# An encoder trunk of two layers on one core: three products of the norms' stages reordered and given other banks, and eight of 22 weight rests per MLP chunk formed by an adding transfer

## The chip, the cores and the metric

The kernel runs on one core of a Trainium2 chip. The metric is the device time of one execution in microseconds (us). TensorE (PE) multiplies, VectorE (DVE) and ScalarE (ACT) work on its results and prepare its operands, GpSimd (POOL) and SyncE (SP) issue transfers here. Each engine runs its own queue strictly in order and waits for the others on semaphores.

## What is computed

The input x is 512 tokens of 1024 features. All matrices are float32.

```python
def sqrelu_mlp(h, w_up, w_down):
    a = jax.nn.relu(h @ w_up)
    return (a * a) @ w_down

def reference(x, ...):
    for i in range(2):
        h = rmsnorm(x, norm_mix[i])
        x = x + (short_conv_mixer(h, ...) if i == 0 else neighborhood_attention_2d(h, ...))
        h = rmsnorm(x, norm_mlp[i])
        x = x + sqrelu_mlp(h, mlp_w_up[i], mlp_w_down[i])      # 1024 -> 4096 -> 1024
    return rmsnorm(x, norm_final)
```

## The kernel before

**Float32 in three products.** TensorE's fast operand type keeps fewer bits than float32. So each operand is split in a rounded part and its rest, and `three` (L426) issues high·high, high·rest and rest·high into one bank. Weights come in units of 128x1024 numbers. For unit w, ScalarE copies the source to the rounded form in slot w % 4 of `w_h` (`hi`, L695) as soon as unit w-4 has been multiplied; VectorE then subtracts it from the source into the same slot of `w_l` (`lo`, L886) and counts that in `w_split`. TensorE waits on `w_split`, and so do SP, which reloads a place of `raw` once its unit is split, and GpSimd.

**Second products.** The convolution's output matrix and each quarter (chunk) of an MLP's down matrix are applied by a Winograd form of the 2x2 block product. It has seven products, P1 to P7, of two weight units each (`second`, L455), which share partial sums in PSUM banks; P6 is added on top of P1, P3 on top of P5, and P7 and P4 on top of P6. `adds` counts the additions of banks into the residual `xs` (L949). The sums of weight blocks are formed in `big`; one of them, T4, by an adding transfer that GpSimd issues (`add_t4`, L346). There are nine such stages, numbered tc 0 to 8. After the stages 0, 4 and 8 (`ENDS`) a norm follows. Their products run in the order `LAST`, those of the other stages in `NORMAL`.

**Norms.** Norm 1 follows stage 0 (before MLP 0), norm 2 follows stage 4 (before the attention), norm 3 follows the attention's output matrix (before MLP 1), norm 4, the final one, follows stage 8. Each works in two halves of tokens: additions to `xs`, squares on ScalarE, the inverse root, two `normalised` (L982), TensorE transposes (L451), then the rounded part (L740) and the rest (L989) of the new activations. In the norms after stages 0, 4 and 8 the first half's norm is worked while P7 is multiplied; P4 has its own loop by token tile (L487), and between its two tiles stand the first half's transposes.

**MLPs.** A chunk has 22 weight units: 8 of the up matrix (units 0 to 7, 24 matrix multiplications of 512 columns each) and 14 of the second product (12 multiplications of 512 columns each). The first chunk of an MLP starts inside the norm before it: units 0, 1 and 2 on the first half of the tokens, then the transposes of the second half, unit 3 on the first half, then units 0 to 3 on the second half (L511 to L517).

**GpSimd's queue** is written out by hand (L393 to L422): T4's addition, four reloads of weight blocks, and behind them the gains of the next norm (`load_gain`, L341), whose wait is for all four `normalised` of the norm before.

Of the kernel before, what the change touches and what calls it, by code (L numbers as in the profile page):

```python
# [5 lines left out]
D = 1024  # L6
# [5 lines left out]
CHUNKS = 4  # L12
# [21 lines left out]
NORMAL = ("P1", "P2", "P6", "P5", "P7", "P3", "P4")  # L34
LAST = ("P1", "P2", "P6", "P5", "P3", "P7", "P4")
N_SECOND = 1 + 2 * CHUNKS
ENDS = (0, CHUNKS, 2 * CHUNKS)
STARTS = (0, 1, CHUNKS + 1)
FIRST_BANK = {"P1": 0, "P6": 0, "P7": 0, "P4": 0, "P5": 2, "P3": 2, "P2": 4}
TARGET = {"P1": (0, 0), "P2": (0, 0), "P6": (0, 1), "P5": (1, 1), "P7": (1, 1), "P3": (0, 1), "P4": (1, 0)}  # L40

# [41 lines left out]
def adds_before(tc):  # L83

    if tc == 0:
        return 0
    return 14 + 12 * (tc - 1) if tc <= CHUNKS else 14 + 12 * CHUNKS + 2 + 8 + 12 * (tc - 1 - CHUNKS)


ADDS_WO = 14 + 12 * CHUNKS + 2  # L90


def adds_after(tc, name):

    order = order_of(tc)
    n = sum(2 for p in order[:order.index(name) + 1] if p != "P2" or tc in ENDS)
    return adds_before(tc) + n


# [5 lines left out]
def encoder(nc, x, x_tok, wave, weights, blocks, small, gains, rpb, out):  # L105
# [3 lines left out]
    with ctx:  # L109
# [73 lines left out]
        def x_part(tc, pos, low):  # L183
            at = 2 * D * ((7 * tc + pos) % X_SLOTS) + (D if low else 0)
            return hx[:, at:at + D].rearrange("p (k t) -> p k t", k=4)
# [62 lines left out]
        w_hi = sem("w_hi")  # L248
        w_split = sem("w_split")
        unit_done = sem("unit_done")  # L250
        tile_done = sem("tile_done")
# [61 lines left out]

        X_COUNT = (4, 12, 15, 16, 17, 18, 19)

        block = ctx.enter_context(nc.Block())

        @block.sync
        def _(sp):
            sp.dma_start(par[:], small).then_inc(par_in, 16)  # L320
            for k in range(KT):
                sp.dma_start(xT[:, k, :], x[k]).then_inc(x_in[k], 16)
                sp.dma_start(raw_all[:, 4 * P * k:4 * P * (k + 1)], wave[k]).then_inc(first_in[k], 16)
            for r in range(4, len(UNIT_OF_RING)):
                sp.wait_ge(w_split, UNIT_OF_RING[r - 4] + 1)
                sp.dma_start(raw_all[:, D * (r % 4):D * (r % 4 + 1)], weights[r]).then_inc(raw_in[r % 4], 16)
                if r == 8:
                    sp.wait_ge(ssq_added, KT - 1)
                    for t in range(4):
                        sp.dma_start(xs[:, t, :], x_tok[t]).then_inc(xs_in, 16)  # L330
            for t in range(4):
                sp.wait_ge(out_ready, t + 1)
                sp.dma_start(out[t], xn[t]).then_inc(stored, 16)
            sp.wait_ge(stored, 16 * 4)

        @block.gpsimd
        def _(pool):
# [8 lines left out]
            def add_t4(tc):  # L346

                pool.wait_ge(t_sum, 3 * tc + 2)
                pool.wait_ge(w_split, second_first(tc) + 4)
                pool.dma_start(Y21, T2, accum_op=ALU.add).then_inc(t4_in, 16)  # L350

            def reload(tc):

                order = order_of(tc)
                for q, name in (((0, "P1"), (3, "P3"), (1, "P7"), (2, "P4")) if order is LAST else
                                ((0, "P1"), (1, "P7"), (3, "P3"), (2, "P4"))):
                    pool.wait_ge(w_split, product_end(tc, order.index(name)))
                    load_block(tc + 1, q)
# [36 lines left out]
            load_gain(2)  # L395
            for tc in range(1, CHUNKS + 1):
                add_t4(tc)
                if tc < CHUNKS:
                    reload(tc)

            load_gain(3)
            pool.wait_ge(w_split, second_first(CHUNKS) + 14)
            pool.memset(v_shift[3][HD:P, :], 0.0).then_inc(shift_zero, 1)
# [14 lines left out]
            load_gain(4)  # L418
            for tc in range(CHUNKS + 1, N_SECOND):
                add_t4(tc)  # L420
                if tc < N_SECOND - 1:
                    reload(tc)  # L422

        @block.tensor
        def _(pe):
# [6 lines left out]
            def unit(w, b, half=None, ready=None):  # L432

                wh, wl = first_form(wh_all, w), first_form(wl_all, w)
                cols = slice(0, SEQ) if half is None else slice(256 * half, 256 * half + 256)
                pe.wait_ge(w_split, w + 1)
                for k in range(KT):
# [17 lines left out]
            def second(tc):  # L455

                order = order_of(tc)
                for pos, name in enumerate(order):
                    w = second_first(tc) + 2 * pos
                    b = FIRST_BANK[name]  # L460
                    if name == "P1":
# [13 lines left out]
                    if name == "P4":  # L475
                        pe.wait_ge(adds, adds_after(tc, "P7"))
                    fresh = name in ("P1", "P5") or (name == "P2" and tc in STARTS)
                    xh, xl = x_part(tc, pos, False), x_part(tc, pos, True)
# [6 lines left out]
                    if pos > 0:  # L485
                        pe.wait_ge(x_lo, 19 * tc + X_COUNT[pos])
                    if name == "P4" and tc in ENDS:  # L487
                        pe.wait_ge(w_split, w + 2)
                        for k in range(4):
# [8 lines left out]
                    for k in range(4):  # L498
                        if k % 2 == 0:
                            pe.wait_ge(w_split, w + k // 2 + 1)  # L500
# [22 lines left out]
            def values_unit(w, tiles, banks, ready):  # L523

                wh, wl = second_form(wh_all, w), second_form(wl_all, w)
                pe.wait_ge(w_split, w + 1)
                i = (w - W_V) % 4
# [56 lines left out]
            def o_step(i, j, t):  # L584

                w, k, b = W_WO + i, 2 * i + j, WO_BANKS[0][t]
                wh, wl = second_form(wh_all, w), second_form(wl_all, w)
                pe.wait_ge(w_split, w + 1)
                pe.wait_ge(hh_ready, k + 1)
# [85 lines left out]
            for half in range(2):  # L675
                for i in range(4):
                    w = W_WO + 4 + i
                    wh, wl = second_form(wh_all, w), second_form(wl_all, w)
                    pe.wait_ge(w_split, w + 1)
                    for a in range(2):  # L680
# [13 lines left out]
        def _(act):  # L694
            def hi(w):  # L695
# [5 lines left out]
                act.wait_ge(unit_done, w - 3)  # L701
                nc.scalar.activation(wh_all[:, w % SLOTS, :], src, ACT.Copy).then_inc(w_hi, 1)  # L702

            def x_first(tc, m):
# [6 lines left out]
            def x_sums(tc, k):  # L711

                act.wait_ge(s_ready, 4 * tc + k + 1)
                if tc and k == 0:
                    act.wait_ge(unit_done, product_end(tc - 1, 6))
                nc.scalar.activation(x_part(tc, 2, False)[:, k, :], S2[:, k, :], ACT.Copy).then_inc(x_hi, 1)
                nc.scalar.activation(x_part(tc, 3, False)[:, k, :], S1[:, k, :], ACT.Copy).then_inc(x_hi, 1)

            def x_rest(tc, pos):

                src = {"P7": hraw[:, 0:4, 256:512], "P3": hraw[:, 4:8, 0:256], "P4": hraw[:, 4:8, 256:512]}[order_of(tc)[pos]]
                act.wait_ge(unit_done, product_end(tc, pos - 4))
                nc.scalar.activation(x_part(tc, pos, False), src, ACT.Copy).then_inc(x_hi, 1)
# [20 lines left out]
            def second(tc):  # L744
                first, order, n = second_first(tc), order_of(tc), {0: 1, CHUNKS: 2, 2 * CHUNKS: 4}.get(tc)
                for pos in range(7):
                    for u in range(2):
# [3 lines left out]
                        if (pos, u) == (0, 0):  # L751
                            x_sums(tc, 3)
                    if pos < 3:
                        x_rest(tc, pos + 4)
                    if n is not None and pos == 4:
                        act.wait_ge(sqa_zero, 1)
# [3 lines left out]
                    if n is not None and pos == 5:  # L760
                        root(n, 0)
                        act.wait_ge(adds, adds_after(tc, "P7"))
                        squares(n, 2, 1)
# [114 lines left out]
        def _(dve):  # L878
# [7 lines left out]
            def lo(w):  # L886

                if w >= W_END:
                    return
# [15 lines left out]
            def x_sums(tc, k):  # L905
                count = 7 + 3 * k if k < 3 else 15
                rest(tc, 2, slice(k, k + 1), S2[:, k:k + 1, :], count)
                rest(tc, 3, slice(k, k + 1), S1[:, k:k + 1, :], count + 1)

# [15 lines left out]
            def x_rest(tc, pos):  # L925
                src = {"P7": hraw[:, 0:4, 256:512], "P3": hraw[:, 4:8, 0:256], "P4": hraw[:, 4:8, 256:512]}[order_of(tc)[pos]]
                if pos == 4:
                    dve.wait_ge(s_ready, 4 * tc + 4)
                rest(tc, pos, slice(0, 4), src, X_COUNT[pos])

# [20 lines left out]
            def evict(tc, pos):  # L951
# [3 lines left out]
                dve.wait_ge(unit_done, product_end(tc, pos))  # L955
                half, f = TARGET[name]
                for t in range(2):
                    add(adds_after(tc, name) - 2 + t, 2 * half + t, f, FIRST_BANK[name] + t)

# [33 lines left out]
            def second(tc):  # L993
                first, order, n = second_first(tc), order_of(tc), {0: 1, CHUNKS: 2, 2 * CHUNKS: 4}.get(tc)
                signal = out_ready if n == 4 else xn_ready
                for pos in range(7):
                    for u in range(2):
# [11 lines left out]
                    if 1 <= pos < 4:  # L1009
                        x_rest(tc, pos + 3)  # L1010
                if n is None:
# [273 lines left out]
```

## Time and profile before

| | |
|---|---|
| median of 3 runs | 1110.87 us (1110.78 to 1112.46) |
| profiled execution | 1112.61 us, span 1110.8 us |
| TensorE busy | 1078.5 us, 97% of the span |
| VectorE busy | 725.4 us, 65% |
| ScalarE busy | 496.9 us, 45% |
| GpSimd busy | 82.8 us, 7% |
| mean granted TensorE clock | 0.989 of full |

The span runs from the first to the last instruction on the core. Matrix multiplications are pipelined, so their durations overlap: what counts is the distance from one start to the next. The granted clock is 1.00 at 2.4 GHz and 0.50 at 1.2 GHz.

### The profile page before, as it was taken

What the parts mean: (1) busy time and instruction counts of PE and PEld (TensorE: products, weight loads), DVE (VectorE), ACT (ScalarE), POOL (GpSimd) and SP (SyncE); (2) the same over time, 40 slices, a digit from 0 to 9 for tenths busy, and PEclk for the clock granted to TensorE, in tenths of its full rate; (3) what the DMA queues carried; (4) which work ended last, traced back from release to release, by engine and by line L of the source; (5) the groups of instructions that cost most, each with busy time, mean ns of one, the idle gap of its engine ahead of it and who ended that gap; (6) DMA issues with size and microseconds to landing.
All of it is one profiled execution on the core that took longest, in us unless ns stands there. A gap on an engine that the chain in (4) does not pass through costs nothing.

```text
span 1110.8 us, 13510 instructions
## 1 busy us (share of the span) xinstructions
PE 1078.5 (97%) x5224; PEld 890.9 (80%) x5224; DVE 725.4 (65%) x1190; ACT 496.9 (45%) x808; POOL 82.8 (7%) x146
## 2 busy tenths in 40 slices
PE   9999997999999999997999999999999999999995
PEld 8888876988888888885887777779988888888874
DVE  5886785676576577576525656636675675685684
ACT  6132254554463464463434444325563464453452
POOL 3470000000000000000020000000000000000000
PEclk9999998999999999998999999999999999999997
DMA  7993243325325334211244323153235235234011
GB/s 236 397 354 99 72 114 113 114 59 188 111 66 177 102 76 171 95 39 38 96 146 161 106 97 103 58 216 106 77 76 190 76 82 185 75 106 159 1 39 76
DMA packets 32959, 134.76 MB, mean 121 GB/s; under 512 B 5312, under 2 KB 5440, under 8 KB 27136
## 3 DMA queue, kind: packets, MB, share of 16 engines
q0 software_dynamic: 12592, 64.65, 18.7%
q1 hardware_dynamic: 20304, 69.25, 18.3%
q8 instruction: 42, 0.69, 0.3%
q14 instruction: 21, 0.17, 0.0%
HBM read 115.37 MB, written 10.48 MB: 113 GB/s over the span
## 4 chain that ended last, share of the span: by engine, by line
PE 84%; DVE 6%; ACT 4%; issue 2%; DMA 2%; SPq 1%; POOL 0%; DVEq 0%; POOLq 0%; ACTq 0%
PE bank L428 27%; PE bank L429 26%; PE bank L430 26%; ACT big L841 2%; PE bank L580 2%; DMA raw<-weights 2%; DVE big L1154 1%; DVE big L1173 1%; PE bank L451 1%; DVE xs L949 1%; PE bank L562 1%; DVE w_l L893 1%; SPq L330 1%; DMA big<-bias_tiles 1%; DVE big L982 0%
## 5 line engine op out<-in xcount | busy, mean ns | idle before, releaser
L428 PE MATMUL bank<-a_h,w_h 128*128 128x512 f32 (+1 forms) x896 | 337.8, 377 | 0.4 <-DVE w_l L893 0.4
L430 PE MATMUL bank<-a_h,w_l 128*128 128x512 f32 (+1 forms) x896 | 335.2, 374 | 0.0
L429 PE MATMUL bank<-a_l,w_h 128*128 128x512 f32 (+1 forms) x896 | 335.2, 374 | 0.0
L428 PE MATMUL bank<-w_h,hx 128*128 128x512 f32 x568 | 225.8, 397 | 19.1 <-DVE xs L949 19.1
L429 PE MATMUL bank<-w_l,hx 128*128 128x512 f32 x568 | 223.7, 394 | 0.0
L430 PE MATMUL bank<-w_h,hx 128*128 128x512 f32 x568 | 223.5, 393 | 0.0
L702 ACT ACTIVATE w_h<-raw 128x1024 fp32r<-128x1024 f32 x115 | 121.2, 1057 | 181.2 <-PE bank L430 149.4
L893 DVE TENSOR_TENSOR w_l<-raw,w_h 128x1024 fp32r<-128x1024 f32 x115 | 139.5, 1221 | 95.3 <-PE bank L430 63.1
L428 PEld LDWEIGHTS bank<-a_h,w_h 128*128 128x128 f32 x896 | 168.8, 188 | 32.9 <-issue 3.5
L430 PEld LDWEIGHTS bank<-a_h,w_l 128*128 128x128 f32 x896 | 168.8, 188 | 30.5
L429 PEld LDWEIGHTS bank<-a_l,w_h 128*128 128x128 f32 x896 | 168.9, 189 | 29.6 <-issue 0.2
L702 ACT ACTIVATE w_h<-big 128x1024 fp32r<-128x1024 f32 x126 | 133.3, 1058 | 121.8 <-PE bank L430 121.8
L893 DVE TENSOR_TENSOR w_l<-big,w_h 128x1024 fp32r<-128x1024 f32 x126 | 151.6, 1219 | 24.4 <-PE bank L430 24.4
L428 PEld LDWEIGHTS bank<-w_h,hx 128*128 128x128 f32 x568 | 108.3, 191 | 44.6 <-DVE xs L949 21.6
L949 DVE TENSOR_TENSOR xs<-bank,xs 128x512 f32<-128x512 f32 x122 | 78.7, 685 | 85.3 <-PE bank L430 85.3
L430 PEld LDWEIGHTS bank<-w_h,hx 128*128 128x128 f32 x568 | 108.3, 191 | 23.1
L429 PEld LDWEIGHTS bank<-w_l,hx 128*128 128x128 f32 x568 | 108.5, 191 | 22.3
L784 ACT ACTIVATE big<-bank 128x512 f32<-128x512 f32 x64 | 38.4, 601 | 173.3 <-PE bank L430 173.3
L898 DVE TENSOR_TENSOR hx<-big,hx 128x256 fp32r<-128x256 f32 (+1 forms) x171 | 90.5, 547 | 20.5 <-ACT hx L709 19.7
L350 POOL DMA_DIRECT2D big<-big x9 | 8.1, 904 | 494.2 <-DVE w_l L893 494.2
L841 ACT ACTIVATE big<-big,stat 128x184 f32<-128x184 f32 (+1 forms) x64 | 29.8, 466 | 31.1 <-DVE stat L1161 31.1
L787 ACT ACTIVATE big<-big 128x512 f32<-128x512 f32 x64 | 39.6, 619 | 0.0
(110 smaller groups left out, 799.0 us busy)
## 6 DMA issues: line engine op xcount, KB each, us to landing
raw<-weights SPq DMA_DIRECT2D x116, 512.0 KB, 3.5
big<-blocks POOLq DMA_DIRECT2D x36, 1024.0 KB, 5.2
big<-big POOLq DMA_DIRECT2D x9, 1024.0 KB, 8.0
bias_tiles<-big POOLq DMA_DIRECT2D x8, 624.0 KB, 9.0
big<-bias_tiles POOLq DMA_DIRECT2D x8, 624.0 KB, 4.0
bias_tiles<-bias_rows POOLq DMA_DIRECT2D x48, 64.0 KB, 12.1
big<-x SPq DMA_DIRECT2D x8, 256.0 KB, 5.1
raw<-wave SPq DMA_DIRECT2D x8, 256.0 KB, 5.3
```

The costliest lines, as they stand in the source:

```text
L330: sp.dma_start(xs[:, t, :], x_tok[t]).then_inc(xs_in, 16)
L428: nc.tensor.matmul(dst, sh, mh, start=start, stop=False, skip_group_check=again)
L429: nc.tensor.matmul(dst, sh, ml, start=False, stop=False, skip_group_check=again)
L430: return nc.tensor.matmul(dst, sl, mh, start=False, stop=stop, skip_group_check=again)
L580: last = nc.tensor.matmul(attn_out[rows, P * b:P * b + P], V_AT[b][c][keys, feats], probT[half][keys, at:at + P], start=c == 0, stop=c == 1)
L702: nc.scalar.activation(wh_all[:, w % SLOTS, :], src, ACT.Copy).then_inc(w_hi, 1)
L784: nc.scalar.activation(hraw[:, m, :], bank[up_bank(n, c, m)][:], ACT.Relu).then_inc(relu_done, 1)
L787: nc.scalar.activation(hraw[:, m, :], hraw[:, m, :], ACT.Square).then_inc(h_ready, 1)
L841: last = nc.scalar.activation(t, t, ACT.Exp, bias=stat[:, half, 1, q:q + 1], accum_out=stat[:, half, 2, q:q + 1])
L893: nc.vector.tensor_tensor(wl_all[:, s, :], src, wh_all[:, s, :].bitcast(f32), ALU.subtract).then_inc(w_split, 1)
L898: nc.vector.tensor_tensor(x_part(tc, pos, True)[:, ks, :], src, x_part(tc, pos, False)[:, ks, :].bitcast(f32), ALU.subtract).then_inc(x_lo, 1)
L949: nc.vector.tensor_tensor(xs[:, t, cols], bank[b][:], xs[:, t, cols], ALU.add).then_inc(adds, 1)
```

## The change

Three things are changed at once. (1) In the stages 0, 4 and 8 the order becomes P1, P2, P5, P6, P3, P7, P4, so P6 stands between P5 and P3, which share banks 2 and 3. The operand places of P5 and P6 are tied to their names. The operand of P4 is prepared one product later on ScalarE and VectorE. (2) In the same stages P4 no longer continues the sums of P7 in banks 0 and 1 but starts fresh in banks 2 and 3. It waits for P3's additions instead of P7's, and P7's banks are added to both of their targets, which makes four additions instead of two. (3) In every MLP chunk the rests of units 2 to 9 (six up units and both units of P1) are no longer VectorE's: ScalarE writes the negated rounded form into `w_l`, and GpSimd issues a transfer that adds the source to it. Whoever waited for such a unit's split waits for that transfer's semaphore.

```diff
-LAST = ("P1", "P2", "P6", "P5", "P3", "P7", "P4")
+LAST = ("P1", "P2", "P5", "P6", "P3", "P7", "P4")
...
+def first_bank(tc, name):
+    return 2 if name == "P4" and tc in ENDS else FIRST_BANK[name]
...
+def by_transfer(w):
+    for first in (W_MLP0, W_MLP1):
+        if first <= w < first + 22 * CHUNKS:
+            return 2 <= (w - first) % 22 < 10
+    return False
+
+def place(w):
+    if by_transfer(w):
+        return sum(1 for v in range(w + 1) if by_transfer(v) and v % SLOTS == w % SLOTS)
+    return sum(1 for v in range(w + 1) if not by_transfer(v))
...
+        def split(w):
+            return (rest_in[w % SLOTS], 16 * place(w)) if by_transfer(w) else (w_split, place(w))
...                                             # SP, GpSimd and PE
-                sp.wait_ge(w_split, UNIT_OF_RING[r - 4] + 1)
+                sp.wait_ge(*split(UNIT_OF_RING[r - 4]))
...
+            def rests(tc):
+                for w in range(second_first(tc) - 8, second_first(tc) + 14):
+                    if by_transfer(w):
+                        pool.wait_ge(w_neg, sum(1 for v in range(w + 1) if by_transfer(v)))
+                        pool.dma_start(wl_all[:, w % SLOTS, :], source(w)[0], accum_op=ALU.add
+                                       ).then_inc(rest_in[w % SLOTS], 16)
...
             reload(0)
             load_gain(2)
             for tc in range(1, CHUNKS + 1):
+                rests(tc)
                 add_t4(tc)
...
             load_gain(4)
             for tc in range(CHUNKS + 1, N_SECOND):
+                rests(tc)
                 add_t4(tc)
...
-                pe.wait_ge(w_split, w + 1)
+                pe.wait_ge(*split(w))
...
                     if name == "P4":
-                        pe.wait_ge(adds, adds_after(tc, "P7"))
-                    fresh = name in ("P1", "P5") or (name == "P2" and tc in STARTS)
+                        pe.wait_ge(adds, adds_after(tc, "P3" if tc in ENDS else "P7"))
+                    fresh = (name in ("P1", "P5") or (name == "P2" and tc in STARTS) or
+                             (name == "P4" and tc in ENDS))
...                                             # ScalarE, in hi(w)
                 nc.scalar.activation(wh_all[:, w % SLOTS, :], src, ACT.Copy).then_inc(w_hi, 1)
+                if by_transfer(w):
+                    nc.scalar.activation(wl_all[:, w % SLOTS, :], src, ACT.Copy, scale=-1.0).then_inc(w_neg, 1)
...
-                    if pos < 3:
+                    if pos < 2:
                         x_rest(tc, pos + 4)
+                    if pos == pos_of(tc, "P6"):
+                        x_rest(tc, 6)
...
-                        act.wait_ge(adds, adds_after(tc, "P7"))
+                        act.wait_ge(adds, adds_after(tc, "P7") - 2)
...                                             # VectorE
-                if w >= W_END:
+                if w >= W_END or by_transfer(w):
                     return
...
+                both = name == "P7" and tc in ENDS
                 for t in range(2):
-                    add(adds_after(tc, name) - 2 + t, 2 * half + t, f, FIRST_BANK[name] + t)
+                    add(adds_after(tc, name) - (4 if both else 2) + t, 2 * half + t, f, FIRST_BANK[name] + t)
+                if both:
+                    for t in range(2):
+                        add(adds_after(tc, name) - 2 + t, 2 + t, 0, FIRST_BANK[name] + t)
...
-                add(at, 2, 0, 0)
+                add(at, 2, 0, 2)
...
-                add(at + 1, 3, 0, 1)
+                add(at + 1, 3, 0, 3)
```

## Rows read from the trace of the kernel before

**Rows 1.** The page: busy time, share of the span and instructions, two engines.
```profile
PE 1078.5 (97%) x5224; PEld 890.9 (80%) x5224; DVE 725.4 (65%) x1190; ACT 496.9 (45%) x808; POOL 82.8 (7%) x146
```
**Rows 2.** Waits, whole span: who waited for whom, total us, times, longest.
```profile
PE bank L428 <- DVE xs L949: 19.1, 6, 5.8
...
PE bank L428 <- DVE w_l L893: 0.4, 1, 0.4
```
**Rows 3.** Timeline of TensorE at norm 1: start, us, idle before and its releaser.
```profile
163.31 0.50 PE L428 MATMUL bank<-w_h,hx 128*128 128x512 f32 x1 [1.38 <-DVE xs L949]
...
174.10 0.39 PE L430 MATMUL bank<-w_h,hx 128*128 128x512 f32 x1
180.29 0.80 PE L428 MATMUL bank<-w_h,hx 128*128 128x512 f32 x1 [5.80 <-DVE xs L949]
...
189.76 0.28 PE L428 MATMUL bank<-a_h,w_h 128*128 128x256 f32 x1
...
198.40 1.91 PE L451 MATMUL bank<-ident,big 128*128 128x128 f32 x16
```
**Rows 4.** Timeline of VectorE at norm 1.
```profile
176.56 2.48 DVE L982 SCALAR_TENSOR_TENSOR big<-xs,nrm,gb 128x1024 f32<-128x1024 f32 x2
178.95 1.28 DVE L949 TENSOR_TENSOR xs<-bank,xs 128x512 f32<-128x512 f32 x2
180.15 2.35 DVE L893 TENSOR_TENSOR w_l<-raw,w_h 128x1024 fp32r<-128x1024 f32 x2
...
187.17 2.48 DVE L989 TENSOR_TENSOR a_l<-bank,a_h 128x512 fp32r<-128x512 f32 x4 [1.03 <-ACT a_h L740]
189.96 0.69 DVE L949 TENSOR_TENSOR xs<-bank,xs 128x512 f32<-128x512 f32 x1 [0.31 <-PE bank L430]
...
194.95 2.48 DVE L982 SCALAR_TENSOR_TENSOR big<-xs,nrm,gb 128x1024 f32<-128x1024 f32 x2
```
**Rows 5.** Timeline of ScalarE at norm 1.
```profile
174.59 1.06 ACT L702 ACTIVATE w_h<-raw 128x1024 fp32r<-128x1024 f32 x1 [0.97 <-PE bank L430]
...
190.69 0.63 ACT L729 ACTIVATE big<-xs 128x512 f32<-128x512 f32 x1 [1.48 <-DVE xs L949]
...
193.93 0.20 ACT L735 ACTIVATE nrm<-nrm 128x2 f32<-128x2 f32 x1 [1.57 <-DVE nrm L971]
```
**Rows 6.** Windows: stretch, length, busy of five engines, granted clock, DMA share, GB/s.
```profile
180.30:185.00 4.70, 4.70 (x11) 3.71 (x12) 2.20 (x2) 1.31 (x4) 0.00 (x0) 0.52 0.48 153
185.00:190.00 5.00, 5.00 (x33) 4.38 (x32) 3.21 (x6) 2.67 (x6) 0.00 (x0) 1.00 0.18 66
...
1065.00:1067.00 2.00, 2.00 (x11) 1.65 (x10) 1.04 (x2) 0.36 (x1) 0.00 (x0) 1.00 0.97 197
```
**Rows 7.** Timeline of VectorE, then TensorE, at norm 4.
```profile
1088.56 0.16 DVE L970 TENSOR_TENSOR nrm<-sqa 128x2 f32<-128x2 f32 x1
...
1102.25 0.69 DVE L949 TENSOR_TENSOR xs<-bank,xs 128x512 f32<-128x512 f32 x1 [2.32 <-PE bank L430]
...
1093.72 0.80 PE L428 MATMUL bank<-w_h,hx 128*128 128x512 f32 x1 [3.36 <-DVE xs L949]
```
**Rows 8.** Timeline of GpSimd: the gains after norms 1 and 3.
```profile
197.73 0.54 POOL L344 DMA_DIRECT2D gb<-gains  x1 [24.25 <-DVE big L982]
...
773.76 0.54 POOL L344 DMA_DIRECT2D gb<-gains  x1 [37.97 <-DVE big L982]
```
**Rows 9.** DMA issues: KB each, median us to landing; last, T4's addition alone.
```profile
raw<-weights SPq DMA_DIRECT2D x116, 512.0 KB, 3.5
...
big<-big POOLq DMA_DIRECT2D x9, 1024.0 KB, 8.0
...
big<-big POOLq DMA_DIRECT2D x1, 1024.0 KB, 7.0
```
**Rows 10.** Timeline of TensorE at norm 3, then of ScalarE in a later chunk.
```profile
773.16 1.91 PE L451 MATMUL bank<-ident,big 128*128 128x128 f32 x16
...
271.95 1.06 ACT L702 ACTIVATE w_h<-raw 128x1024 fp32r<-128x1024 f32 x1 [1.66 <-PE bank L430]
```

More of the change, by code:

```diff
@@ L39 @@
 FIRST_BANK = {"P1": 0, "P6": 0, "P7": 0, "P4": 0, "P5": 2, "P3": 2, "P2": 4}
+X_SLOT_OF = {"P1": 0, "P2": 1, "P6": 2, "P5": 3}
 TARGET = {"P1": (0, 0), "P2": (0, 0), "P6": (0, 1), "P5": (1, 1), "P7": (1, 1), "P3": (0, 1), "P4": (1, 0)}
@@ L86, in adds_before, with x_index @@
         return 0
-    return 14 + 12 * (tc - 1) if tc <= CHUNKS else 14 + 12 * CHUNKS + 2 + 8 + 12 * (tc - 1 - CHUNKS)
-ADDS_WO = 14 + 12 * CHUNKS + 2
+    return 16 + 12 * (tc - 1) if tc <= CHUNKS else 16 + 12 * CHUNKS + 4 + 8 + 12 * (tc - 1 - CHUNKS)
+ADDS_WO = 16 + 12 * CHUNKS + 4
 def adds_after(tc, name):
     order = order_of(tc)
-    n = sum(2 for p in order[:order.index(name) + 1] if p != "P2" or tc in ENDS)
+    done = order[:order.index(name) + 1]
+    n = sum(2 for p in done if p != "P2" or tc in ENDS) + (2 if tc in ENDS and "P7" in done else 0)
     return adds_before(tc) + n
+def first_bank(tc, name):
+    return 2 if name == "P4" and tc in ENDS else FIRST_BANK[name]
+def x_index(tc, pos):
+    return X_SLOT_OF.get(order_of(tc)[pos], pos)
+def by_transfer(w):
[7 more added lines that the diff above has]
+    return sum(1 for v in range(w + 1) if not by_transfer(v))
 def product_end(tc, pos):
@@ L183, in x_part @@
         def x_part(tc, pos, low):
-            at = 2 * D * ((7 * tc + pos) % X_SLOTS) + (D if low else 0)
+            at = 2 * D * ((7 * tc + x_index(tc, pos)) % X_SLOTS) + (D if low else 0)
             return hx[:, at:at + D].rearrange("p (k t) -> p k t", k=4)
@@ L249, in encoder @@
         w_split = sem("w_split")
+        w_neg = sem("w_neg")
+        rest_in = [sem(f"rest_in{s}") for s in range(SLOTS)]
         unit_done = sem("unit_done")
@@ L312, in source, with x_count, pos_of @@
             return Y_SOURCE[name][:, D * u:D * (u + 1)], *there
-        X_COUNT = (4, 12, 15, 16, 17, 18, 19)
+        def split(w):
+            return (rest_in[w % SLOTS], 16 * place(w)) if by_transfer(w) else (w_split, place(w))
+        def x_count(tc, pos):
+            return {"P1": 4, "P2": 12, "P6": 15, "P5": 16}.get(order_of(tc)[pos], 13 + pos)
+        def pos_of(tc, name):
+            return order_of(tc).index(name)
         block = ctx.enter_context(nc.Block())
@@ L348, in add_t4 @@
                 pool.wait_ge(t_sum, 3 * tc + 2)
-                pool.wait_ge(w_split, second_first(tc) + 4)
+                pool.wait_ge(*split(second_first(tc) + 3))
                 pool.dma_start(Y21, T2, accum_op=ALU.add).then_inc(t4_in, 16)
+            def rests(tc):
[4 more added lines that the diff above has]
+                                       ).then_inc(rest_in[w % SLOTS], 16)
             def reload(tc):
@@ L356, in reload @@
                                 ((0, "P1"), (1, "P7"), (3, "P3"), (2, "P4"))):
-                    pool.wait_ge(w_split, product_end(tc, order.index(name)))
+                    for u in range(2):
+                        pool.wait_ge(*split(product_end(tc, order.index(name)) - 2 + u))
                     load_block(tc + 1, q)
@@ L401, in _ @@
             load_gain(3)
-            pool.wait_ge(w_split, second_first(CHUNKS) + 14)
+            pool.wait_ge(*split(second_first(CHUNKS) + 13))
             pool.memset(v_shift[3][HD:P, :], 0.0).then_inc(shift_zero, 1)
@@ L459, in second @@
                     w = second_first(tc) + 2 * pos
-                    b = FIRST_BANK[name]
+                    b = first_bank(tc, name)
                     if name == "P1":
@@ L485, in second @@
                     if pos > 0:
-                        pe.wait_ge(x_lo, 19 * tc + X_COUNT[pos])
+                        pe.wait_ge(x_lo, 19 * tc + x_count(tc, pos))
                     if name == "P4" and tc in ENDS:
-                        pe.wait_ge(w_split, w + 2)
+                        pe.wait_ge(*split(w + 1))
                         for k in range(4):
@@ L499, in second @@
                         if k % 2 == 0:
-                            pe.wait_ge(w_split, w + k // 2 + 1)
+                            pe.wait_ge(*split(w + k // 2))
                         if pos == 0:
@@ L525, in values_unit @@
                 wh, wl = second_form(wh_all, w), second_form(wl_all, w)
-                pe.wait_ge(w_split, w + 1)
+                pe.wait_ge(*split(w))
                 i = (w - W_V) % 4
@@ L587, in o_step @@
                 wh, wl = second_form(wh_all, w), second_form(wl_all, w)
-                pe.wait_ge(w_split, w + 1)
+                pe.wait_ge(*split(w))
                 pe.wait_ge(hh_ready, k + 1)
@@ L678, in _ @@
                     wh, wl = second_form(wh_all, w), second_form(wl_all, w)
-                    pe.wait_ge(w_split, w + 1)
+                    pe.wait_ge(*split(w))
                     for a in range(2):
@@ L715, in x_sums @@
                     act.wait_ge(unit_done, product_end(tc - 1, 6))
-                nc.scalar.activation(x_part(tc, 2, False)[:, k, :], S2[:, k, :], ACT.Copy).then_inc(x_hi, 1)
-                nc.scalar.activation(x_part(tc, 3, False)[:, k, :], S1[:, k, :], ACT.Copy).then_inc(x_hi, 1)
+                nc.scalar.activation(x_part(tc, pos_of(tc, "P6"), False)[:, k, :], S2[:, k, :], ACT.Copy).then_inc(x_hi, 1)
+                nc.scalar.activation(x_part(tc, pos_of(tc, "P5"), False)[:, k, :], S1[:, k, :], ACT.Copy).then_inc(x_hi, 1)
             def x_rest(tc, pos):
                 src = {"P7": hraw[:, 0:4, 256:512], "P3": hraw[:, 4:8, 0:256], "P4": hraw[:, 4:8, 256:512]}[order_of(tc)[pos]]
-                act.wait_ge(unit_done, product_end(tc, pos - 4))
+                before = ("P1", "P2", "P6")[pos - 4]
+                act.wait_ge(unit_done, product_end(tc, pos_of(tc, before)))
                 nc.scalar.activation(x_part(tc, pos, False), src, ACT.Copy).then_inc(x_hi, 1)
@@ L906, in x_sums @@
                 count = 7 + 3 * k if k < 3 else 15
-                rest(tc, 2, slice(k, k + 1), S2[:, k:k + 1, :], count)
-                rest(tc, 3, slice(k, k + 1), S1[:, k:k + 1, :], count + 1)
+                rest(tc, pos_of(tc, "P6"), slice(k, k + 1), S2[:, k:k + 1, :], count)
+                rest(tc, pos_of(tc, "P5"), slice(k, k + 1), S1[:, k:k + 1, :], count + 1)
             def sums_of_x(tc, m):
@@ L928, in x_rest @@
                     dve.wait_ge(s_ready, 4 * tc + 4)
-                rest(tc, pos, slice(0, 4), src, X_COUNT[pos])
+                rest(tc, pos, slice(0, 4), src, x_count(tc, pos))
             def sums_of_y(tc, i):
@@ L1008, in second @@
                             normalised(n, 1, signal)
-                    if 1 <= pos < 4:
+                    if 1 <= pos < 3:
                         x_rest(tc, pos + 3)
+                    if pos == pos_of(tc, "P6") + 1:
+                        x_rest(tc, 6)
                 if n is None:
```

## The prediction

> **What bounds the kernel now.** The page comes first: TensorE is busy for 1078.5 of 1110.8 us, VectorE for 725.4, ScalarE for 496.9 [rows 1]. So VectorE's and ScalarE's work counts only where TensorE waits for it. The table of waits says where: TensorE waits 19.1 us in six waits for additions to `xs` (L949), and 0.4 us in all for a weight's rest [rows 2]. The reader is to see that the rests which part 3 takes from VectorE are practically never what TensorE waits for: the chance of a gain from them is 0.4 us. The timeline places the six waits at norms 1, 2 and 4, two each. At norm 1 they are 1.38 us before P3, which needs P5's additions, and 5.80 us before P4, which needs P7's [rows 3]. Norm 2 repeats the pair; norm 4 has 1.38 and 3.36 us [rows 7]; together 2 x 7.18 + 4.74 = 19.1. After the long wait the granted clock is 0.52 for 4.7 us, so P4's first matmuls start every 0.43 us instead of 0.227 [rows 6], which costs another 2.2 us or so.
>
> **Part 1, the order.** With P6 (5.4 us) between P5 and P3 the 1.38 us go, at norms 1, 2 and 4. The operand of P4 is prepared a product later, by two instructions (1.05 and 1.22 us) that are still finished more than one product before P4. All times below are therefore 1.38 us earlier than before, and P7 ends at E = 174.33 - 1.38 = 172.95 (174.10 plus one distance of 0.227) [rows 3].
>
> **Part 2, P4's own banks, at norm 1.** The first half's norm still hangs on P7's end through ScalarE's queue (its copy at 174.59 waits for P7, the root stands behind it) [rows 5], so the two `normalised` end 4.70 us after E (176.56 + 2.48) [rows 4], at 177.65. P4's first tile now runs at once, E to 175.65 (12 x 0.227). The transposes follow the normalised tiles and end near 178.5, P4's second tile at 181.2. VectorE decides from there: four additions, 2.5 (twice the 1.28 for two, less overlap), end 180.1; two rests, 2.3, end 182.4; P4's first addition, 0.6, 183.0; the first of four rests of activations, 0.6, 183.6 [rows 4]. TensorE starts unit 0 there, with 2.4 us of new idle before it, instead of at 189.76 [rows 3]. At norm 2 this is the whole story: 6.2 us gained, and the second half shifts with it, since its norm (6.8 us from the last addition's end, 190.65, to 197.43) starts as much earlier. Gain at norm 2: 6.2 us, 2.2 less if the new idle stretches throw the clock to half.
>
> **Norm 4** is the tail of the kernel. Here P4's operand rest (1.1 us net) now lies between P3's additions and the norm, so the norm starts at 1088.56 - 1.38 + 1.1 = 1088.3 and its `normalised` end 0.3 us earlier, at 1092.1 [rows 7]. Four additions, 2.5, and P4's two, 1.2, end at 1095.8; P4 itself ends at 1094.3 and is hidden. Before, the last addition ended at 1102.94 [rows 7]. All behind it is unchanged. Gain: 7.1 us.
>
> **Part 3, where it does not show.** In a chunk that has another before it, unit 2's rounded copy starts at 271.95 and lasts 1.06 [rows 10], the negation ends at 274.1, and GpSimd is free by then. TensorE needs unit 2 at 285.5. The transfer may take 11 us. ScalarE's iteration of an up unit grows from 3.4 to about 4.4 us and stays under the unit's 5.44 (24 x 0.227). Units 3 to 9 have 5 us of slack or more beyond a 5 us landing. The 1.2 us per unit that VectorE saves buy nothing, since it was not waited for.
>
> **Part 3, where it shows: units 2 at norms 1 and 3.** TensorE multiplies unit 2 on the first half of the tokens before the second half's transposes. GpSimd's queue now holds unit 2's transfer behind `load_gain`, and this waits for all four `normalised`: at norm 1 it went out at 197.73, 0.30 us after the last ended (194.95 + 2.48) [rows 4, 8]. The transfer can't be issued before 0.54 us after that. Step by step at norm 1: the four activation rests end at 185.4, the last addition at 186.0, its squares 186.8, the rounded copy of unit 2 187.8, the negation 188.8 (new, ahead of the root in ScalarE's queue), the root 189.0; from the root's start to the `normalised` it was 1.02 us (193.93 to 194.95), so they end at 192.4 [rows 4, 5]; the gains go out at 192.65, unit 2's transfer at 193.2.
>
> *How long it takes* no row shows: 512 KB, adding. The last megabyte of T4, with nothing beside it, landed in 7.0 us and moved 197 GB/s at a DMA share of 0.97, so its data took 5.3 us and 1.7 are fixed [rows 6, 9]; half the size gives 4.35 us. Bounds: 3.5 us, a plain 512 KB; 8.0, the median of the full megabyte beside other loads [rows 9]. I take 5.2, as the gains' 512 KB go out 0.54 us ahead in the same queue. By the Trainium skill (DMA: Bandwidth & Descriptors, Anatomy of one DMA) a transfer costs about 2.0 us plus its bytes at 436 GB/s, estimated 3.2 us here; the trace's T4 at 197 GB/s speaks against using that for an adding transfer, and with it the sum below would be 4 us lower.
>
> So unit 2 starts at 198.4. TensorE got there at 183.6 + 5.7 = 189.3 and has idled for 9 us; unit 2 then runs at half clock, 5.0 us (distances twice 0.12) instead of 2.87 (a third of 189.76 to 198.40) [rows 3], as after the 5.80 us wait [rows 6]. It ends at 203.4; before, at 198.40. Norm 1 loses 5.0 us, its gains counted in.
>
> At norm 3, where parts 1 and 2 change nothing, the second half's norm is about 0.6 us earlier (two rests fewer on VectorE, two negations more on ScalarE). The gains go out at 773.76 - 0.6 = 773.15 [rows 8], unit 2's transfer at 773.7, it lands at 778.9, the unit ends at 783.9 against 773.16 [rows 10]. Loss: 10.7 us.
>
> Unit 4 of these chunks is the next that could be late (free 6.0 us after the transposes, its transfer issued at 8.6, landed at 13.8, needed at 14.4): nothing, or 3 us each if it takes 8.
>
> **The sum.** -6.2 (norm 2) -7.1 (norm 4) +5.0 (norm 1) +10.7 (norm 3) = +2.4 us. The profiled execution took 1112.61 us, 1.8 around its span of 1110.8; by it the time is 1115.0. It lies at the upper end of the three runs, so I put the sum on their median: 1110.87 + 2.4 = 1113.3 us.
>
> **Rivals.**
> *A, the other side: unit 2 comes early enough or the clock recovers at once.* Each us of landing counts twice, and so does the half clock. With 3.5 us and no slow stretch the sum is 2.4 - 2 x 1.7 - 2 x 2.1 = -5.2: 1105.7 us. It is faster at all once landing plus clock loss are under 6.1 us, against my 5.2 + 2.1. For it: the isolated T4 scaled gives 4.35. Against: a clock of 0.52 after a wait of 5.80 us and also after 3.36.
> *B, the new short waits cost the clock.* Between P7 and unit 0 TensorE now has waits of 0.7, 0.3 and 2.4 us with transposes between. If that brings the half clock, norm 2 loses 2.2 us (at norm 1 the wait for unit 2 hides it), and with a slow landing of 6.5 us the sum is 2.4 + 2.2 + 2.6 = +7.2: 1118.1. Against it, the transposes before P4's second tile fall in the stretch from 185 to 190, and its clock is 1.00 [rows 6]. The Trainium skill says (TensorE: Matmul & The Clock Gate, Part 1 and the notes on transposes) that transposes don't count as activity; by that rule this case is likelier.
> *C, the transfers pile up inside the chunks.* Their data take 2.7 us each by T4's rate, a unit's load 1.5 or so, per 5.44 us of TensorE: they fit. If adding into the rounded type runs at half of T4's rate, they need 6.8 and fall behind by 1.4 us per unit, 8 units in 8 chunks less 5 us of slack: some +50, 1160. No row shows such a transfer, none speaks for it.
> *D, GpSimd's order does not delay unit 2* would need `load_gain` to pass early; the row at 197.73 excludes it.
>
> **How the numbers follow.** Forecast 0.57 (from -1 to +6 around the sum), A 0.25, B 0.14, C 0.04. The range leaves out C and the ends of A and B: 1105.5 to 1119.5. A measurement of this kernel tells 0.2% from nothing, 2.2 us. Slower by more: 0.33 of the forecast's 0.57, all of B and C: 0.51. Within: 0.17 of the forecast, 0.05 of A: 0.22. Faster: 0.07 and 0.20: 0.27.
>
> **What would show it.** The waits of TensorE for L949 fall from 19.1 us to under 1 at P3 and P4; instead it waits for the unit 2 transfer twice, 8 to 10 us, at the first chunk of each MLP, ended by a DMA into `w_l`, each followed by a clock near 0.5. GpSimd's first adding transfer of a chunk at norms 1 and 3 stands directly behind the gains. The tail after P7 is 7 us shorter. No wait stands at unit 2 of the other six chunks. The forecast is wrong if unit 2's transfer goes out before the gains, if it lands in under 4 us, or if TensorE waits for rests inside the chunks.

## The result, and the profile after

The changed kernel takes 1119.93 us, the median of 3 runs (1118.5 to 1120.27), against 1110.87 before: a ratio of 1.0073 with a 95% interval of 1.0053 to 1.0093. It is slower by 9.1 us. The forecast was slower by 2.4 us, 1113.3, with a range to 1119.5; the way was right, the size was not, and the median lies 0.4 us above the range. All medians below are of the fast runs: one run of "transfers first" (1202.42 us) and one of "the gains behind" (2189.9 us) stood far apart from the others of the same kernel and are left out.

The page and the waits of TensorE after the change, to be held against [rows 1, 2]:

```profile
PE 1079.5 (97%) x5224; PEld 893.7 (80%) x5224; DVE 653.9 (59%) x1132; ACT 556.6 (50%) x872; POOL 138.8 (12%) x210
```
```profile
PE bank L477 <- DMA w_l<-raw: 17.6, 2, 9.6
PE bank L477 <- DVE a_l L1048: 4.8, 2, 2.7
...
PE bank L500 <- DVE big L1041: 1.6, 2, 0.9
```

The 19.1 us that TensorE waited for additions to `xs` are gone. In their place stand two waits for a transfer into `w_l`, 17.6 us together, and 6.4 us of short waits. VectorE is relieved of 71 us, and the kernel is slower all the same. TensorE's timeline at norm 1, norm 2 and norm 3 shows where the waits stand [rows 3]:

```profile
175.87 2.29 PE L500 MATMUL bank<-ident,big 128*128 128x128 f32 x16 [0.69 <-DVE big L1041]
...
183.02 0.36 PE L477 MATMUL bank<-a_h,w_h 128*128 128x256 f32 x1 [2.10 <-DVE a_l L1048]
...
198.52 0.58 PE L477 MATMUL bank<-a_h,w_h 128*128 128x256 f32 x1 [8.02 <-DMA w_l<-raw]
...
530.88 0.47 PE L477 MATMUL bank<-w_h,a_h 128*128 128x512 f32 x1 [2.69 <-DVE a_l L1048]
...
781.64 0.58 PE L477 MATMUL bank<-a_h,w_h 128*128 128x256 f32 x1 [9.61 <-DMA w_l<-raw]
786.92 2.34 PE L500 MATMUL bank<-ident,big 128*128 128x128 f32 x16
```

The reader is to see that unit 0 starts 6.7 us earlier than before (183.02 against 189.76), and that unit 2 then waits 8.02 us. GpSimd's queue shows why: the gains first, unit 2's transfer directly behind, at norm 1 and at norm 3 [rows 8].

```profile
191.61 0.54 POOL L382 DMA_DIRECT2D gb<-gains  x1 [18.76 <-DVE big L1041]
192.14 1.86 POOL L395 DMA_DIRECT2D w_l<-raw  x2
...
774.69 0.54 POOL L382 DMA_DIRECT2D gb<-gains  x1 [37.21 <-DVE big L1041]
775.22 1.84 POOL L395 DMA_DIRECT2D w_l<-raw  x2
```

The clock after each new wait, as windows (stretch, length, busy of five engines, granted clock, DMA share, GB/s) [rows 6]:

```profile
183.00:190.50 7.50, 7.48 (x48) 7.29 (x48) 4.92 (x12) 4.64 (x8) 0.00 (x0) 0.77 0.27 88
198.50:203.80 5.30, 5.28 (x24) 5.28 (x25) 0.00 (x0) 0.00 (x0) 0.00 (x0) 0.50 0.84 244
530.90:536.00 5.10, 5.10 (x15) 4.01 (x16) 3.10 (x6) 1.87 (x5) 0.00 (x0) 0.67 0.25 88
781.70:786.90 5.20, 5.20 (x24) 5.20 (x25) 0.00 (x0) 0.00 (x0) 0.00 (x0) 0.50 0.79 241
```

A budget by stage comes from the starts of TensorE's groups in the two timelines. "Norm 1" and "norm 2" run from P1's first matmul to the transposes of the norm's second half, "norm 3" from the first half's transposes to the second's, "norm 4" from P1 of stage 8 to the end. In us:

| stage | forecast | changed kernel | 1 and 2 alone | 3 alone | transfers first |
|---|---|---|---|---|---|
| norm 1 (before: 58.39) | +5.0 | +5.75 | -4.82 | +10.2 | -0.2 |
| norm 2 (57.99) | -6.2 | -3.88 | -4.13 | -0.2 | -3.9 |
| norm 3 (13.21) | +10.7 | +12.08 | 0.0 | +11.9 | +0.4 |
| norm 4 (54.89) | -7.1 | -7.56 | -7.56 | -1.1 | -7.6 |
| the chunks between (2 x 266.59) | 0 | 0.0 | 0.0 | 0.0 | 0.0 |

From unit 4 of each MLP's first chunk to P1 of its last, TensorE takes to 0.01 us what it took before. The start of the kernel and the first units behind norms 1 and 3 add 0.2 us together (the start alone varies by up to 1.4 us between the profiled executions of this study), so the span grows by 6.6, from 1110.8 to 1117.4. The profiled execution grows by 7.7 (1120.27 against 1112.61): the time around its span is 2.9 us, against 1.8 before. The median of before happened to lie 1.7 us under its profiled execution, that of after 0.3. Hence 9.1.

### The profile page after: what moved, and what is told of

It is laid out like the page before. It is cut to its first block, busy times and chain, and to the rows that moved or that the text cites. A ratio compares the mean times of both kernels' runs of the same rounds, so it can differ in the third digit from the quotient of the medians.

```text
span 1117.4 us, 13592 instructions
## 1 busy us (share of the span) xinstructions
PE 1079.5 (97%) x5224; PEld 893.7 (80%) x5224; DVE 653.9 (59%) x1132; ACT 556.6 (50%) x872; POOL 138.8 (12%) x210
## 4 chain that ended last, share of the span: by engine, by line
PE 83%; DVE 8%; ACT 4%; issue 3%; DMA 2%; POOL 0%; DVEq 0%; SPq 0%; ACTq 0%
PE bank L477 27%; PE bank L478 26%; PE bank L479 26%; ACT big L896 2%; PE bank L630 2%; DVE w_l L948 1%; DVE big L1215 1%; DVE big L1234 1%; DMA w_l<-raw 1%; DVE big L1041 1%; DVE xs L1004 1%; PE bank L612 1%; PE bank L500 1%; DMA big<-bias_tiles 1%; ACT w_h L752 0%
## 5 line engine op out<-in xcount | busy, mean ns | idle before, releaser
L477 PE MATMUL bank<-a_h,w_h 128*128 128x512 f32 (+1 forms) x896 | 340.6, 380 | 20.1 <-DMA w_l<-raw 17.6
L477 PE MATMUL bank<-w_h,hx 128*128 128x512 f32 x568 | 221.8, 391 | 0.0
L479 PE MATMUL bank<-w_h,hx 128*128 128x512 f32 x568 | 221.1, 389 | 0.0
L479 PEld LDWEIGHTS bank<-a_h,w_l 128*128 128x128 f32 x896 | 171.7, 192 | 30.3
L948 DVE TENSOR_TENSOR w_l<-big,w_h 128x1024 fp32r<-128x1024 f32 x110 | 131.9, 1217 | 6.3 <-PE bank L479 6.3
L477 PEld LDWEIGHTS bank<-w_h,hx 128*128 128x128 f32 x568 | 106.6, 188 | 22.5 <-issue 0.7
L479 PEld LDWEIGHTS bank<-w_h,hx 128*128 128x128 f32 x568 | 106.6, 188 | 22.3
L1004 DVE TENSOR_TENSOR xs<-bank,xs 128x512 f32<-128x512 f32 x128 | 82.0, 685 | 69.2 <-PE bank L479 69.2
L948 DVE TENSOR_TENSOR w_l<-raw,w_h 128x1024 fp32r<-128x1024 f32 x67 | 80.9, 1219 | 30.1 <-ACT w_h L752 29.8
L395 POOL DMA_DIRECT2D w_l<-raw x48 | 42.0, 890 | 214.6 <-ACT w_l L754 214.6
L971 DVE TENSOR_TENSOR big<-big 128x256 f32<-128x256 f32 x36 | 15.3, 425 | 86.3 <-ACT big L842 86.3
L754 ACT ACTIVATE w_l<-raw 128x1024 fp32r<-128x1024 f32 x48 | 50.2, 1046 | 0.0
```

What stands on the lines that cost most here:

```text
L395: pool.dma_start(wl_all[:, w % SLOTS, :], source(w)[0], accum_op=ALU.add).then_inc(rest_in[w % SLOTS], 16)
L477: nc.tensor.matmul(dst, sh, mh, start=start, stop=False, skip_group_check=again)
L479: return nc.tensor.matmul(dst, sl, mh, start=False, stop=stop, skip_group_check=again)
L754: nc.scalar.activation(wl_all[:, w % SLOTS, :], src, ACT.Copy, scale=-1.0).then_inc(w_neg, 1)
L948: nc.vector.tensor_tensor(wl_all[:, s, :], src, wh_all[:, s, :].bitcast(f32), ALU.subtract).then_inc(w_split, 1)
L1004: nc.vector.tensor_tensor(xs[:, t, cols], bank[b][:], xs[:, t, cols], ALU.add).then_inc(adds, 1)
```

## The experiments

**Parts 1 and 2 alone.** The same kernel without transfers.

```diff
-            return 2 <= (w - first) % 22 < 10
+            return False
```

> Parts 1 and 2 alone, no transfers. Theory (the whole loss is unit 2's late transfer at norms 1 and 3): norms 1 and 2 each give 3.9 us, what norm 2 gave in the changed kernel, norm 4 gives 7.6, norm 3 nothing: -15.4 us against before, about 1095.5 us. Rival 1 (the reordering itself costs at norm 1 too, through its new short waits and the half clock): norm 1 gives under 2 us, 1098 or more. Rival 2 (64 transfers cost time all over the kernel, also outside the span): the gain is larger than 17 us, below 1094.

Measured: 1095.4 us (1094.93 to 1095.98), a ratio of 0.9856 (0.984 to 0.9873). That is the theory's number. Norm 1 gives 4.8 us, more than norm 2 in the changed kernel (3.9), so rival 1 falls, and the gain stays under 17 us, so rival 2 falls.

**Part 3 alone.** The kernel before with `by_transfer`, `place`, `split`, `rests` and the negation added, in the order and banks of before.

> Part 3 alone, order and banks as before. Theory: at norm 1 the gains go out near 197.2, unit 2's transfer at 197.75, it lands 6.4 us later (as in the changed kernel) and the unit runs at half clock for 5.3 us, ending at 209.4 instead of 198.4: +11.0; norm 3 +12.5; all chunks unchanged: +23.5 us, 1134.4 us. Rival 2: the other chunks grow as well, each by some tenths of a us or more, above 1136. Rival 3 (parts 1 and 2 gave little and part 3 costs only what the changed kernel lost): about 1120 to 1125.

Measured: 1133.54 us (1132.17 to 1134.01), 1.0199 (1.0184 to 1.0214), against 1134.4 expected. Its span grew by 21.0 us: 22.1 at norms 1 and 3, less 1.3 at norms 2 and 4; TensorE waits for the transfer twice, 17.7 us, as in the changed kernel. The two halves of the change are thus -15.4 and +22.7 us on their own medians (1110.8 in this comparison).

**Transfers first.** The changed kernel, but GpSimd issues those of units 2 and 3 of the two first chunks ahead of the gains.

```diff
             reload(0)
+            rests(1, 1)                # units 2 and 3 only
             load_gain(2)
...
+            rests(CHUNKS + 1, 1)
             load_gain(4)
```

> The changed kernel with the transfers of units 2 and 3 of the two first chunks ahead of the gains in GpSimd's queue. Theory (the wait is made by the queue, load_gain being ahead): at norm 3 the transfer goes out near 764 and is there before TensorE: all 12 us come back; at norm 1 it goes out near 188.0, when ScalarE's negation ends, lands near 193, and the wait falls from 8.0 to 2 or 3 us: 8 us back. About 1099.5 us. Rival 4 (the transfer itself is what is slow, not its place in the queue): the landing gets longer than 8 us and less than half of this comes back, above 1109.

Measured: 1101.33 us, 0.9909 (0.9893 to 0.9926): 18.6 us less than the changed kernel, about 2 less than expected. The order in one queue is the cause, and rival 4 falls. Norm 3 gives back 11.7 us and norm 1 6.0, where 8 were expected; the transfer at norm 3 took 8.0 us to land, but it went out 11 us earlier, counted from the first half's transposes, and nothing waited for it. What stays is a 3.02 us wait at norm 1, where ScalarE's negation is what comes last:

```profile
188.70 0.90 POOL L395 DMA_DIRECT2D w_l<-raw  x1 [15.37 <-ACT w_l L756]
190.69 0.89 POOL L395 DMA_DIRECT2D w_l<-raw  x1 [1.09 <-ACT w_l L756]
192.24 0.56 POOL L382 DMA_DIRECT2D gb<-gains  x1 [0.66 <-DVE big L1043]
```
```profile
193.99 0.39 PE L479 MATMUL bank<-a_h,w_h 128*128 128x256 f32 x1 [3.02 <-DMA w_l<-raw]
```

The rows are GpSimd's and TensorE's timelines. The transfer landed 5.25 us after its issue here.

**Units 2 and 3 of the first chunks on VectorE**, 60 transfers left.

```diff
-            return 2 <= (w - first) % 22 < 10
+            return 2 <= (w - first) % 22 < 10 and w - first > 3
```

> The changed kernel with units 2 and 3 of the two first chunks back on VectorE; 60 of 64 transfers stay. Theory: nothing waits for those 60, so it is as fast as parts 1 and 2 alone, 1095.5 us, within 1 us of that kernel. Rival 2 (the transfers cost time all over, or outside the span, where the changed kernel's profiled execution has 2.9 us against 1.8): 1 us or more slower than parts 1 and 2 alone.

Measured: 1092.88 us (1092.17 to 1094.45), 0.9837 (0.9822 to 0.9852). So four of the 64 transfers make the whole loss of part 3. And it is 2.5 us faster than parts 1 and 2 alone, which neither theory had. In the profiled executions the chunks are equal to 0.01 us and 1.65 us of the difference stand at norm 2, with the same waits; the mean clock is 0.997 against 0.994. The windows after the wait of 2.1 us at norm 1 and around that of 2.7 us at norm 2 are of one execution; the clock fell after the first and not after the second:

```profile
183.00:188.00 5.00, 5.00 (x31) 5.00 (x31) 2.96 (x7) 2.01 (x5) 0.00 (x0) 0.67 0.22 85
...
516.00:521.00 5.00, 2.29 (x11) 1.68 (x10) 4.67 (x7) 1.95 (x5) 0.00 (x0) 1.00 0.62 210
```

So the question became what the clock does there.

**The gains behind the transfers**, with the same wait ahead of both.

```diff
             reload(0)
+            pool.wait_ge(xn_ready, 4)
+            rests(1, 1)
             load_gain(2)
...                                             # the same with (xn_ready, 12) ahead of load_gain(4)
```

> The changed kernel with the same wait for all four normalised tiles, but the gains' transfer behind those of units 2 and 3 instead of ahead. Theory (the gains' 512 KB ahead lengthen the landing, 6.4 us in the changed kernel against 5.2 with the queue empty): the transfer goes out 0.54 us earlier and lands 1.2 us faster, at norms 1 and 3: 3.4 us less than the changed kernel, about 1116.5 us. Rival 5 (unit 3's transfer right behind, or the adding itself, sets the landing): only the 0.54 us twice, 1118.8 us.

Measured: 1113.04 us, 1.0018 (1.0009 to 1.0028), 6.9 us less than the changed kernel, twice the theory's 3.4. At norm 1:

```profile
191.40 1.82 POOL L395 DMA_DIRECT2D w_l<-raw  x2 [18.77 <-DVE big L1045]
192.52 1.26 POOL L382 DMA_DIRECT2D gb<-gains  x1
```
```profile
196.11 0.58 PE L481 MATMUL bank<-a_h,w_h 128*128 128x256 f32 x1 [7.32 <-DMA w_l<-raw]
```

From issue to TensorE's start it is 4.7 us here and 5.15 at norm 3, against 6.38 (192.14 to 198.52) and 6.42 in the changed kernel. Unit 3's transfer is right behind in both, so it is the gains ahead that cost 1.3 to 1.7 us; that and the earlier issue (0.54 us at each norm) make 4.0 us. Most of the rest is the clock: it came back inside unit 2, which took 4.4 and 4.5 us instead of 5.3. And these runs have 1.8 us around their spans, not 2.9. Rival 5 (1118.8) falls.

**The short waits filled.** Parts 1 and 2 alone, with matmuls of constants that nothing reads.

```diff
                         last.then_inc(tile_done, 1)
                         if tc < N_SECOND - 1:
+                            for _ in range(3):
+                                nc.tensor.matmul(bank[4][:, 0:P], ones[:], ident[:], start=True, stop=True)
...
                         last.then_inc(unit_done, 2)
+                        if tc < N_SECOND - 1:
+                            pe.wait_ge(adds, adds_after(tc, "P7"))
+                            for _ in range(9):
+                                nc.tensor.matmul(bank[0][:, 0:P], ones[:], ident[:], start=True, stop=True)
```

> Parts 1 and 2 alone, plus 3 matmuls of constants before the first half's transposes and 9 before the first unit, at norms 1 and 2, whose results nothing reads; they fill TensorE's new waits of 0.7 and 2.1 to 2.7 us. Theory (those waits bring the half clock, as the granted clock of 0.72 at norm 1 and the 1.7 us at norm 2 say): norm 1 becomes 1.6 and norm 2 1.7 us shorter, clock 0.998 or more: 1092.1 us. Rival 6 (the clock falls for another reason, or the fill delays the unit): 1095 or more.

Measured: 1092.46 us (1092.35 to 1093.65), against 1095.4 without the filling in the comparison before (where the kernel before took 1110.8 us, here 1111.47). Norm 1 is 1.5 us shorter (52.07 against 53.57), norm 2 1.6 (52.24 against 53.86; the kernel with 60 transfers, whose clock did not fall at norm 2, had 52.21 there). The granted clock stays at 1.00 through both norms; behind norm 2's wait:

```profile
520.00:527.00 7.00, 7.00 (x36) 5.85 (x35) 5.29 (x10) 2.39 (x5) 0.40 (x1) 1.00 0.24 76
```

So the half clock after the short waits is a real term, some 3 us in the kernel of parts 1 and 2.

**The order alone**, P4 on P7's banks as before.

> Part 1 alone (P6 between P5 and P3), banks and additions as before, no transfers. Theory: 1.38 us at norms 1 and 2; at norm 4 only 0.3, because P4's operand rest now lies ahead of the norm on VectorE: -3.1 us, 1107.7 us. Rival 7 (1.38 three times): 1106.7.

Measured: 1108.16 us (1107.1 to 1109.43) against 1111.47, 0.997 (0.996 to 0.998): -3.3 us. The interval holds both the theory's -3.1 and the rival's -4.1; what speaks against three times 1.38 is the profiled execution, where norm 4 gives only 0.56 us. Norm 1 gives 0.93 and norm 2 2.05. P4 starts 1.67 us earlier at both, but at norm 1 6.2 us of what follows run at half clock instead of 4.6, and at norm 2 3.9 instead of 4.8. So the right total is in part luck.

**The banks alone**, in the order of before.

> Part 2 alone (P4 in its own banks, four additions after P7), order as before, no transfers. Theory: norm 1 gives 3.4 us (4.8 less 1.38), norm 2 2.8, norm 4 7.3: -13.5 us, 1097.3 us. Rival 8 (the two parts only work together, P4 being held by P3's additions or P5's wait): under 8 us.

Measured: 1099.15 us (1096.98 to 1101.08), 0.9889 (0.9872 to 0.9906): -12.3 us. This is 1.2 us short of the theory's -13.5, and not by its terms: in the profiled execution, the fastest of the four and the one without the fall of the clock, norms 1, 2 and 4 give 4.7, 4.1 and 6.4 us, against 3.4, 2.8 and 7.3. Rival 8 falls. Part 2 is most of the gain of 15.4 us, part 1 the other 3. The wide spread goes with the clock: the spans and mean clocks of the four runs are 1094.8 at 0.998, 1096.1 and 1097.6 at 0.996, and 1098.9 at 0.995. The profiled execution is the one at 0.998. Its clock is 1.00 in the 8.2 us behind norm 2's wait of 2.7 us (521.3 to 529.5); in that of parts 1 and 2 alone it is 0.64 in the 4.7 us behind the same wait (519.3 to 524.0).

**Three kernels on one chip, five rounds.** The filled kernel again, the filled kernel with the 60 transfers, and a version with the norm's chain shortened.

> The filled kernel again, on the chip of the two others, as their measure: 1092.4 us as before, within 1 us.

> The filled kernel (parts 1 and 2 and 12 filling matmuls at norms 1 and 2) plus the 60 transfers for which nothing waits. Theory: the 2.5 us by which 60 transfers seemed faster than none were the clock after the short waits, so with the waits filled both kernels are equal within 0.7 us, 1092.2. Rival 10 (relieving VectorE of 60 rests does give time): 1.5 us or more faster than the filled kernel without transfers.

Measured: 1093.07 us (1092.77 to 1093.56) and 1092.83 (1092.47 to 1093.54). They are equal within their spread. With the clock out of the way 60 transfers give nothing that shows, though VectorE's busy time falls from 728.0 to 658.1 us:

```profile
PE 1075.5 (99%) x5272; PEld 891.2 (82%) x5272; DVE 728.0 (67%) x1196; ACT 496.8 (46%) x808; POOL 82.7 (8%) x146
```
```profile
PE 1076.3 (99%) x5272; PEld 892.1 (82%) x5272; DVE 658.1 (60%) x1136; ACT 553.1 (51%) x868; POOL 134.8 (12%) x206
```

These are the page's busy times, first without the transfers, then with them.

The version with the shorter chain, against parts 1 and 2 with the three filling matmuls ahead of the transposes:

```diff
-                        lo(first + 2 * pos + u + 3)
+                        if n is None or (pos, u) != (5, 1):
+                            lo(first + 2 * pos + u + 3)
...
                         if (pos, u) == (5, 0) and n is not None:
+                            lo(first + 14)             # while VectorE waits for the root
                             inverse_rms(n, 0)
...
-                lo(first + 15)
                 dve.wait_ge(tile_done, 1 if tc == 0 else 2 if tc == CHUNKS else 4)
                 add(at, 2, 0, 2)
                 if n < 4:
                     a_rest(n, 0)
+                lo(first + 15)
...
                     squares(n, 2 + t, 0)
-                hi(first + 16)
+                    if t == 0:
+                        hi(first + 16)
                 root(n, 1)
```

> Parts 1 and 2, the 3 filling matmuls before the transposes, and the norm's chain shortened on VectorE and ScalarE: the rest of unit 0 is formed while VectorE waits for the root, that of unit 1 after the activations' first rests, and ScalarE rounds unit 2 between two squares instead of ahead of the root. Theory (VectorE's queue between P7 and unit 0 sets norms 1 and 2): unit 0 starts 2.3 us earlier, the second half's norm ends 2.9 us earlier, each of the two norms gives 2.7 us against the filled kernel: about 1087 us. Rival 9 (the chain through ScalarE or TensorE's own work is next late at once): 1090 or more.

Measured: 1088.81 us (1088.37 to 1089.26), 0.979 (0.9777 to 0.9803), 4.3 us under the filled kernel, of 5.4 expected, and so between the theory's 1087 and rival 9's 1090. Norm 1 takes 49.97 us against 52.07 and norm 2 50.16 against 52.24. It is the fastest kernel of this study, 31 us under the changed one, and has no transfer of part 3 in it. Of the filling matmuls only the 3 ahead of the transposes are left in it.

## Why the prediction was right in its way and wrong in its size

**What bounds the kernel: right.** That rests taken from VectorE would not show was read from 0.4 us of waits, and the equal chunks and the pair of filled kernels show it.

**What came as forecast.** The waits for `xs` are gone, TensorE waits twice for unit 2's transfer (8.0 and 9.6 us of the 8 to 10 forecast), which stands directly behind the gains, at half clock after each, and at no unit 2 of the other six chunks.

**Part 1: right in its total.** -3.1 us by its terms (twice 1.38 and 0.3), -3.3 measured alone; the terms themselves were too small (1.67, 1.67 and 0.56) and the clock took some back.

**Norm 4: right, 0.5 us short.** 7.6 us gained, 7.1 forecast. P4's operand rest does lie ahead of the norm (VectorE, 1099.81). TensorE then has no wait at all there, and the tail waits for VectorE's six additions in a row, which end at 1109.57.

**Norm 2: the step that failed is the clock, put at nothing.** Forecast -6.2, measured -3.88. The 36 matmuls from 530.88 to the transposes took 9.9 us instead of 8.2, 1.7 us of half clock; the other 0.6 us are a start of unit 0 at 44.2 instead of 43.6 us after P1's. This was rival B, given 0.14, and put aside because the transposes before P4's second tile ran at a clock of 1.00. That row has no wait before unit 0 in it, and so did not bear on the question. The filled kernel shows the term and its size, 1.5 us at norm 1 and 1.6 at norm 2. Rival B's whole sum, the half clock at norm 2 and a landing of 6.5 us, was 1118.1; both happened, and of the sums in the prediction it is the nearest to 1119.93.

The Trainium skill says (TensorE: Matmul & The Clock Gate, Part 4: PE-mode transpose) that a transpose does not count as TensorE being busy in the same way as other work. No run here separates transposes from idle time, and the same transposes and the same wait left the clock at 1.00 at norm 2 of the kernel with 60 transfers.

**Norms 1 and 3: the mechanism was right, the landing was sized too short.** Unit 2's transfer was behind the gains, the gains behind all four normalised tiles, TensorE stood before unit 2 for 8.0 and 9.6 us and ran it at half clock. The landing was 6.4 us and not 5.2 (+1.2 at each), and unit 2 took 5.3 and not 5.0 us. At norm 1 an issue 0.7 us earlier than forecast, counted from P1, took some of it back, which is luck: 5.75 against 5.0, and 12.08 against 10.7. For the gains ahead 0.85 us were laid on, and they cost 1.3 to 1.7. The 4.35 us scaled from the megabyte of T4 were themselves 0.35 to 0.8 too low, by the 4.7 and 5.15 us measured with nothing ahead.

**The sum.** +0.75 (norm 1), +2.3 (norm 2), +1.4 (norm 3), -0.5 (norm 4) and +0.2 elsewhere make the span's +6.6 of the forecast +2.4. Another 1.1 us lie outside the span and 1.4 between the profiled executions and the medians. What makes the time around the span 2.9 instead of 1.8 us stays open: two of the changed kernel's three runs have it and one has not (1118.5 at a span of 1116.7), and no experiment was made on it. It does not need the transfers: the four runs of parts 1 and 2 alone, which have none, show 2.1 to 2.7 us.

**Rival A** (faster) is excluded by the landings. In none of the runs was landing plus clock loss under 6.1 us with the gains ahead. **Rival C** fell: the 25 transfers between 230 and 480 us land in 5.6 us (median, at most 7.4), and TensorE never waits for them.

## What to carry to other kernels

Before work is moved to an idle engine's transfers, look at what stands ahead of it in that engine's queue: here a load that waits for a norm held a transfer back by 4 us at norm 1 and by 11 at norm 3, while the engine it relieved had nothing waiting for it. A change of several parts should be taken apart before it is dropped: two of these three were worth 15 us, and the third cost 23. Where TensorE is the bound, count a new wait of 2 to 3 us at its own length plus the clock that it may cost (1.5 to 1.7 us each here). Cheap matmuls can fill it; shortening VectorE's queue, which made the wait, gave another 4.3 us here.

## What the runs showed of the hardware

An adding transfer of 512 KB from SBUF to SBUF took 4.5 us at least and 5.8 in the median to land, against 3.5 for a plain load in the kernel before; a plain 512 KB transfer 0.54 us ahead in the same queue lengthened it by 1.3 to 1.7 us. Unit 3's, issued 0.57 us behind unit 2's, took 8.3 us. Beside the adding ones the plain loads landed in 4.3 us instead of 3.5 in the median, and nothing waited for them. The granted clock fell to half after waits of 2.1 and 2.7 us in some profiled executions and not in others, and once after the first and not after the second within one; with it goes a spread of 4 us between runs of one kernel (part 2 alone); with waits of 7 to 10 us it fell every time (six waits in three kernels), and came back 3.2 to 6.2 us after work began again.
